# Two norms in a row folded into one: both weights on the input, one joint factor at the drain

**Profiler page.** How to read it: one execution, slowest core, us unless ns; L and a number is a source line. 1 busy time by engine, 2 the same in 40 slices (tenths; PEclk the granted TensorE clock), 3 DMA queues, 4 the chain that set the end, 5 groups by cost and what they waited for, 6 DMA issues and landing times.

```text
span 3172.2 us, 37428 instructions
## 1 busy us (share of the span) xinstructions
PE 3022.0 (95%) x13606; PEld 2470.2 (78%) x13606; DVE 1592.8 (50%) x1835; ACT 1208.7 (38%) x1599; POOL 528.1 (17%) x517
## 2 busy tenths in 40 slices
PE   7999988889999999799999889999999998999998
PEld 6888876768788887588888668888888886788886
DVE  6665356387566634633336844333333436843323
ACT  5553242359555523422223243222323225632221
POOL 1111010235311101211101111110111102511110
PEclk9999999889999999899999999999999999999999
DMA  4322331100122222222222112222322232222222
GB/s 159 104 95 77 105 123 69 53 14 1 54 93 95 91 91 89 77 94 104 81 98 88 54 40 99 100 85 92 106 102 93 83 103 93 80 93 101 93 88 76
DMA packets 47162, 272.63 MB, mean 86 GB/s; under 512 B 5936, under 2 KB 7776, under 8 KB 24800
## 3 DMA queue, kind: packets, MB, share of 16 engines
q1 hardware_dynamic: 47072, 271.42, 24.7%
HBM read 269.29 MB, written 2.11 MB: 86 GB/s over the span
## 4 chain that ended last, share of the span: by engine, by line
PE 86%; DVE 6%; ACT 3%; issue 2%; POOL 2%; DMA 1%; SPq 0%; POOLq 0%; DVEq 0%; ACTq 0%
PE bank L465 27%; PE bank L466 26%; PE bank L467 26%; PE bank L752 1%; DVE w_lo L1568 1%; ACT probs L1285 1%; POOL sq_sum L2331 1%; PE bank L889 1%; PE bank L478 0%; PE bank L664 0%; DVE rs L1574 0%; DVE cy L2032 0%; PE bank L768 0%; PE bank L767 0%; DVE rc L2205 0%
## 5 line engine op out<-in xcount | busy, mean ns | idle before, releaser
L465 PE MATMUL bank<-h_hi,w_hi 128*128 128x512 f32 x2624 | 1037.4, 395 | 46.0 <-DVE h_lo L1580 23.8
L466 PE MATMUL bank<-h_lo,w_hi 128*128 128x512 f32 x2624 | 1027.0, 391 | 0.0
L467 PE MATMUL bank<-h_hi,w_lo 128*128 128x512 f32 x2624 | 1026.8, 391 | 0.0
L1568 DVE TENSOR_TENSOR w_lo<-w_raw,w_hi 128x2048 fp32r<-128x2048 f32 (+2 forms) x282 | 576.7, 2045 | 580.1 <-ACT w_hi L1040 579.4
L465 PEld LDWEIGHTS bank<-h_hi,w_hi 128*128 128x128 f32 x2624 | 496.2, 189 | 163.6 <-issue 39.2
L1040 ACT ACTIVATE w_hi<-w_raw 128x2048 fp32r<-128x2048 f32 (+2 forms) x282 | 474.8, 1684 | 334.7 <-PE bank L467 306.4
L466 PEld LDWEIGHTS bank<-h_lo,w_hi 128*128 128x128 f32 x2624 | 496.4, 189 | 106.4 <-issue 3.9
L467 PEld LDWEIGHTS bank<-h_hi,w_lo 128*128 128x128 f32 x2624 | 495.7, 189 | 104.7
L465 PE MATMUL bank<-act_hi,w_hi 128*128 128x512 f32 x1056 | 411.7, 390 | 7.3 <-DVE hid L1694 4.7
L467 PE MATMUL bank<-act_hi,w_lo 128*128 128x512 f32 x1056 | 410.9, 389 | 0.0
L466 PE MATMUL bank<-act_lo,w_hi 128*128 128x512 f32 x1056 | 410.8, 389 | 0.0
(11 more groups left out here) (324 smaller groups left out, 2901.2 us busy)
## 6 DMA issues: line engine op xcount, KB each, us to landing
w_raw<-in_w_up SPq DMA_DIRECT2D x132, 1024.0 KB, 4.9
w_raw<-in_w_down SPq DMA_DIRECT2D x96, 704.0 KB, 4.1
w_raw<-in_w_wout SPq DMA_DIRECT2D x12, 1024.0 KB, 4.9
w_raw<-in_w_ple SPq DMA_DIRECT2D x16, 640.0 KB, 3.9
w_raw<-in_w_ein SPq DMA_DIRECT2D x6, 1024.0 KB, 4.9
w_raw<-in_w_kproj SPq DMA_DIRECT2D x4, 1024.0 KB, 4.8
w_raw<-in_w_qproj SPq DMA_DIRECT2D x4, 1024.0 KB, 4.9
w_raw<-in_w_ogate SPq DMA_DIRECT2D x4, 1024.0 KB, 4.8
```

Of the source, the lines that this page charges most:

```text
L465: pe.matmul(out, wh, mh, start=first, stop=False)
L466: pe.matmul(out, wh, ml, start=False, stop=False)
L467: return pe.matmul(out, wl, mh, start=False, stop=final)
L1568: dve.tensor_tensor(w_lo[j % 2][:, 0:n], w_raw[j % 2][:, 0:n], w_hi[j % 2][:, 0:n].bitcast(F32), ALU.subtract).then_inc(w_lo_done, 1)
```

**Timings so far.**

- median of 3 runs: 3171.48 us (3171.16 to 3171.92)
- the profiled execution, its own time: 3174.03 us
- its span: 3172.2 us
- mean granted TensorE clock: 0.977
- TensorE busy: 3022.0 us, 95% of the span
- VectorE busy: 1592.8 us, 50%
- ScalarE busy: 1208.7 us, 38%
- GpSimd busy: 528.1 us, 17%
- read from HBM: 269.29 MB, 86 GB/s over the span

**Task.**

```
def rmsnorm(x, g):
    return x * rsqrt(mean(x * x, axis=-1) + EPS) * g          # EPS = 1e-6

# end of the first half
gate = sigmoid(rmsnorm(x, norm_ple[1]) @ ple_gate[1])
x = x + gate * (p[1] @ ple_proj[1])
x = rmsnorm(x, norm_final)
# start of the second half
h = x + 0.5 * (silu(n @ wg) * (n @ wu)) @ wd                  # n = rmsnorm(x, norm_ffn1_2[0])
```

**Modification.** Let y be x before the first half's final norm, g1 and g2 the two norms' weights. The first norm makes z = y * g1 / sqrt(mean(y^2) + eps), the second n = z * g2 / sqrt(mean(z^2) + eps). Put together, n = y * g1 * g2 / sqrt(mean((y * g1)^2) + eps * mean(y^2) + eps^2). So:

- h_hi and h_lo of up2 are made from y with the product of both weights (`gain_two`), by `hi_of_two` and `lo_of_two`. The first four chunks (`EARLY`) have buffers of their own (`g_hi`, `g_lo`) and are made inside ple1; the other four are made after ple1's last matmul, which still reads h_hi.
- Inside ple1 ScalarE takes two squares of each chunk, y^2 and (y * g1)^2 (`squares_of_both`), and GpSimd adds both, into `sq_sum` and `sq_sum_two`.
- `stats_of_both` makes three products with constant matrices behind up2's first segment: ones x sq_sum_two and eps x sq_sum into one bank, ones x sq_sum into another. `roots_of_both` takes both roots, `factors_of_both` the reciprocal of the joint one, which drains up2.
- z itself, the residual of the layer, is made by `final_one` (one reciprocal, eight products in place) behind tiles 0, 1 and 20 of up2's VectorE work: 2, 3 and 3 chunks.
- The bodies of ple1 are written out for ScalarE and VectorE instead of looped.

```diff
+EARLY = 4
+FINAL_ONE = {0: range(0, 2), 1: range(2, 5), NF - 2: range(5, ND)}
...
+            def stats_of_both(stage):
+
+                pe.wait_ge(fold_set, 2)
+                pe.wait_ge(sq_added, 9 * (PREP_OF[stage] + 1))
+                pe.matmul(bank[STAT][:], ones[:], sq_sum_two, start=True, stop=False)
+                pe.matmul(bank[STAT][:], eps_ones[:], sq_sum[:], start=False, stop=True).then_inc(stat_done, 1)
+                pe.matmul(bank[CONV_A][:], ones[:], sq_sum[:], start=True, stop=True).then_inc(stat_done, 1)
...
+            def squares_of_both(m):
+
+                at = 9 * PREP_OF["final1"] + 2 * m
+                act.wait_ge(x_ready, x_before("final1") + m + 1)
+                act.wait_ge(sq_added, at + 1)
+                act.activation(sq[:], x[:, m], ACT.Square).then_inc(sq_done, 1)
+                act.wait_ge(sq_added, at + 2)
+                act.activation(silu_g[:], x[:, m], ACT.Square, scale=col("final1", m)).then_inc(sq_done, 1)
+
+            def hi_of_two(m):
+
+                if m == 0:
+                    act.wait_ge(fold_set, 3)
+                act.activation(input_of(2, m)[0], x[:, m], ACT.Copy, scale=gain_two[:, m:m + 1]).then_inc(h_hi_done, 1)
+
+            def roots_of_both():
+
+                n = PREP_OF["final1"]
+                act.wait_ge(stat_done, n + 1)
+                act.activation(rs[:], bank[STAT][:], ACT.Sqrt, bias=eps_two[:, 0:1], scale=1.0 / D).then_inc(root_done, 1)
+                act.wait_ge(stat_done, n + 2)
+                act.activation(rs_one[:], bank[CONV_A][:], ACT.Sqrt, bias=eps[:, 0:1], scale=1.0 / D).then_inc(root_done, 1)
...
                         act.wait_ge(acc_free, FREE0[stage] + 2 * m + 1)
                         act.activation(ple_t[:, u], ple_t[:, u], ACT.Sigmoid).then_inc(sig_done, 1)
+                        if l == 1:
+                            squares_of_both(m)
+                            if m < EARLY:
+                                hi_of_two(m)
+                            continue
                         wait_x(nxt, m)
                         square(nxt, m)
-                pairs(act, ND // 2, body)
+                if l == 1:
+                    for i in range(ND // 2):
+                        body(i)
+                else:
+                    pairs(act, ND // 2, body)
...
                 elif stage == "final1":
-                    root("final1")
-                    for m in range(ND):
-                        prepare("up2", m)
+                    act.wait_ge(seg_done, SEGS_BEFORE[J0["ple1"] + ND])
+                    for m in range(EARLY, ND):
+                        hi_of_two(m)
...
+                        if n == 2 and isinstance(i, int) and f in FINAL_ONE:
+                            final_one(FINAL_ONE[f])
...
+            def lo_of_two(m):
+
+                hi, lo = input_of(2, m)
+                dve.wait_ge(h_hi_done, H_COUNT["up2"] + m + 1)
+                dve.scalar_tensor_tensor(out=lo, in0=x[:, m], scalar=gain_two[:, m:m + 1], in1=hi.bitcast(F32), op0=ALU.mult,
+                                         op1=ALU.subtract).then_inc(h_lo_done, 1)
...
+            def final_one(chunks):
+
+                n = PREP_OF["up2"]
+                if chunks[0] == 0:
+                    dve.wait_ge(root_done, n + 1)
+                    dve.reciprocal(rs_one[:], rs_one[:]).then_inc(rs_done, 1)
+                dve.wait_ge(rs_done, n + 1)
+                for m in chunks:
+                    dve.wait_ge(h_hi_done, H_COUNT["up2"] + ND)
+                    dve.wait_ge(h_lo_done, H_COUNT["up2"] + ND)
+                    dve.scalar_tensor_tensor(out=x[:, m], in0=x[:, m], scalar=col("final1", m), in1=rs_one[:], op0=ALU.mult,
+                                             op1=ALU.mult).then_inc(x_ready, 1)
...
+                if l == 1:
+                    dve.memset(eps_two[:], EPS * EPS).then_inc(fold_set, 1)
+                    dve.memset(eps_ones[:], EPS).then_inc(fold_set, 1)
+                    one, two = VC["final1"], VC["ffn2"]
+                    dve.tensor_tensor(gain_two[:], vec[:, one:one + ND], vec[:, two:two + ND], ALU.mult).then_inc(fold_set, 1)
+                    dve.wait_ge(fold_set, 3)
...
                         split_w(j0 + u + 1 if not isinstance(i, int) else j0 + m + 1, j0 + m + 2)
+                        if l == 1 and 1 <= m <= EARLY:
+                            lo_of_two(m - 1)
                         dve.wait_ge(seg_done, s0 + 2 * m + 1)
...
                 elif stage == "final1":
-                    final("final1", "final1", x_ready, x_before("up2"))
-                    for m in range(ND):
-                        split_x("up2", m)
+                    for m in range(EARLY, ND):
+                        lo_of_two(m)
...
+            def squares_of_both():
+
+                clear("final1")
+                pool.memset(sq_sum_two, 0.0).then_inc(sq_added, 1)
+                done, added = ND * PREP_OF["final1"], 9 * PREP_OF["final1"]
+                for m in range(ND):
+                    pool.wait_ge(sq_done, done + 2 * m + 1)
+                    pool.wait_ge(sq_added, added + 2 * m + 1)
+                    pool.tensor_tensor(sq_sum[:], sq_sum[:], sq[:], ALU.add).then_inc(sq_added, 1)
+                    pool.wait_ge(sq_done, done + 2 * m + 2)
+                    pool.wait_ge(sq_added, added + 2 * m + 2)
+                    pool.tensor_tensor(sq_sum_two, sq_sum_two, silu_g[:], ALU.add).then_inc(sq_added, 1)
```

More of the change, by code:

```diff
@@ L271, in build @@
         with ExitStack() as part:
+            beyond_act = sb("beyond_act", [P, 2 * NF * T], to=part)
+            g_hi = sb("g_hi", [P, EARLY, T], F32R, to=part)
+            g_lo = sb("g_lo", [P, EARLY, T], F32R, to=part)
+            rs_one = sb("rs_one", [P, T], to=part)
+            eps_ones = sb("eps_ones", [P, P], to=part)
+            eps_two = sb("eps_two", [P, 1], to=part)
+            gain_two = sb("gain_two", [P, ND], to=part)
+        with ExitStack() as part:
             e_hi = sb("e_hi", [P, ND, T], F32R, to=part)
@@ L365, in build, with input_of @@
         out_ready, stored = sem("out_ready"), sem("stored")
+        fold_set, sq_sum_two = sem("fold_set"), hid[:, 1]
+        def input_of(n, k):
+            return (g_hi[:, k], g_lo[:, k]) if n == 2 and k < EARLY else (h_hi[:, k], h_lo[:, k])
         y_of = [hid[:, 0], hid[:, 1], sq[:], silu_g[:], taps_in[:, 0, PAD:], taps_in[:, 1, PAD:], hid[:, 0], hid[:, 1]]
@@ L491, in body @@
                                     pe.wait_ge(h_lo_done, H_COUNT[stage] + k + 1)
-                                mm = three(bank[2 * u + g][:], *tile_of(slot, g * ND + k), h_hi[:, k], h_lo[:, k],
+                                mm = three(bank[2 * u + g][:], *tile_of(slot, g * ND + k), *input_of(n, k),
                                            k == 0, k == ND - 1)
@@ L495, in body @@
                             if isinstance(i, int) and 2 * f + g == (1 if n == 0 else 0):
-                                stats(stage)
+                                (stats_of_both if n == 2 else stats)(stage)
                 pairs(pe, NF // 2, body, peel=1)
@@ L1010, in _ @@
                     attention()
-                elif stage == "final1":
-                    stats("final1")
                 elif stage == "ein":
@@ L1117, in body @@
                             split_w(j0 + f + 1)
-                            if f == 0:
+                            if f == 0 and n == 2:
+                                roots_of_both()
+                            elif f == 0:
                                 root(stage)
@@ L1688, in body @@
                         if isinstance(i, int) and f == 0:
-                            norm_factors(stage)
+                            if n == 2:
+                                factors_of_both()
+                            else:
+                                norm_factors(stage)
                         dve.wait_ge(seg_done, s0 + 2 * f + 1)
@@ L1715, in down, with factors_of_both @@
                 pairs(dve, ND // 2, body)
+            def lo_of_two(m):
[3 more added lines that the diff above has]
+                                         op1=ALU.subtract).then_inc(h_lo_done, 1)
+            def factors_of_both():
+                n = PREP_OF["final1"]
+                dve.wait_ge(root_done, n + 1)
+                dve.reciprocal(rs[:], rs[:]).then_inc(rs_done, 1)
+                dve.wait_ge(rs_done, n + 1)
+            def final_one(chunks):
+                n = PREP_OF["up2"]
+                if chunks[0] == 0:
+                    dve.wait_ge(root_done, n + 1)
+                    dve.reciprocal(rs_one[:], rs_one[:]).then_inc(rs_done, 1)
+                dve.wait_ge(rs_done, n + 1)
+                for m in chunks:
[3 more added lines that the diff above has]
+                                             op1=ALU.mult).then_inc(x_ready, 1)
             def ple(l):
@@ L1736, in body @@
                         add_to_x(nxt, m, ple_t[:, u], 1.0)
```

(10 more changed lines are left out.)

**Outcome.** Run time stayed within half a per cent, down by 0.34%.

The changed kernel takes 3160.79 us (median of 7 runs, 3157.67 to 3162.92) against 3171.48 us before (7 runs, 3170.92 to 3173.24): 10.7 us less, a ratio of 0.9966 with a 95% interval of 0.9954 to 0.9977. The forecast was 3161.6 us and 9.9 us less. The profiled execution took 3160.79 us with a span of 3159.0.

A forecast was written before the change was run, and what follows sets the result against it. TensorE, busy 95% of the span, bounds the kernel, idling at the seam behind ple1. Segment 2's end moves from 1332.0 to 1322.1, with 8.6 us given back inside ple1: 3171.5 - 9.9 = 3161.6 us, range 3153.0 to 3166.5.

The forecast's parts named there:

- The place and the sign: Seam between the halves, behind ple1: TensorE busy only 16.8 of 37 us; the change gains 9.9 us there.
- The loop in ple1: Ple1, drain to next drain: additions lengthen the 6.31 us loop to 8.42 or 7.74, giving back 8.6 us.
- the wait of w_lo for GpSimd: Ple1: w_lo waits for GpSimd's sums, 0.2 us in tiles 0 to 3 and 6, 0.8 in tiles 4 and 5.
- The seam: Behind ple1: last drain at 1303.1, TensorE gap of 3.1 us before chunk 4, segment 2 ends at 1322.1.
- The clock: Up2's first segment: half clock follows TensorE's 3.1 us gap; gain 9.9 us, or 11.3 were the clock held.
- What I costed at nothing: Up2 and set-up: second root and reciprocal, eight products, three set-up instructions and transfers fit under cover, costing 0.
- final_one's cover: Up2's VectorE work: 2 us of cover behind tile 0, 3 behind tile 1, likewise in tile 20.
- the four early chunks: Ple1: chunks 0 to 3 of up2's input made ready early; their hi adds 0.63 us, lo 0.65, in four tiles each.
- Ple1 absorbs it all: Rival, ple1: additions fit under TensorE's 6.80 us per tile; gain 18.5 us, 3153.0; chance 0.12.
- No waits between VectorE and GpSimd, or the clock held: Rival, ple1 and seam: last drain at 1300.5, shorter seam; gain 13 or 15 us, 3156.5 to 3158.5; chance 0.17.
- the small gain: Rival: w_lo waits 1.1 us in seven tiles, or three fp32 products at half clock; 3165 to 3170; chance 0.13.

The follow-up runs named there:

- the short second sum: Changed kernel with GpSimd's second sum of each chunk over 16 of 512 columns: ple1's first to last drain 54.33 us, first drain to segment 2's end 72.5.
- the short square: Changed kernel with GpSimd's second sum and ScalarE's second square both over 16 columns: first to last drain 51.43 us, to segment 2's end 69.4.
- the other order: Changed kernel; in ple1 w_hi directly behind the sigmoid ahead of the squares, w_lo then lo_of_two behind the addition to x: 3151.99 us, ratio 0.9934.
- the run with both orders: Changed kernel; in ple1 w_hi directly behind sigmoid, w_lo then lo_of_two behind addition to x; hi of chunks 4 to 6 ahead of last squares: 3148.54 us.
- the gap filled: Changed kernel plus 16 unused matmuls between chunks 3 and 4 of up2's first segment: first drain to segment 2's end 73.23 us.
- the kernel before with the other order: Kernel before, no folding, ple1 bodies written out, w_hi directly behind the sigmoid, w_lo behind the addition to x: first to last drain 47.60 us, to segment 2's end 84.32.

**Why the prediction was right, and where its terms were off.**

**The place and the sign.** The serial stretch behind ple1 was the only place where TensorE stood idle near the change, and it is where the time came from. Between the same two points the forecast was 86.65 - 9.9 = 76.7 us, measured 75.7.

**The loop in ple1: right in kind, too large by 2.2 us.** I forecast 8.6 us lost there; it was 55.53 - 49.09 = 6.4. The term that was mis-sized most, by 1.4 of the 2.2, is the wait of w_lo for GpSimd. I counted 0.2 in the tiles with hi_of_two and in the last, and 0.8 in two: together 2.6. The loops of 8.10 hold nothing of it (6.31 + 0.61 + 0.61 + 0.66 is 8.19 already), the two of 7.43 hold 0.6 each, as the short second sum showed: together 1.2. The other 0.8 is spread over the seven loops, each 0.1 shorter than my terms without the wait (8.22, 6.94 and 8.36 against 8.10, 6.82 and 8.26). An overlap of 0.1 us is no wait. That the additions stand in a loop, and that engines which are half idle hide nothing there, was shown from both sides: the short square took 2.9 us out, the other order everything.

**The Trainium skill's rule** ("GPSIMD Engine Reference", Specifications: GpSimd contends with VectorE instructions that have two SBUF inputs) held, but for an overlap of 0.1 us, which cost nothing. w_lo and h_lo waited where a sum had 0.75 us and more to go, and with the second sum shortened the wait was gone. A drain, whose one input lies in PSUM, did not wait: in the run with both orders the drain at 1292.14 and the sum at 1292.49 overlap by 0.34 us and take 0.69 and 1.28, as when alone.

**The seam: too short by 1.2 us.** From the last drain to the end of segment 2 I had 1322.1 - 1303.1 = 19.0, measured 1318.39 - 1298.21 = 20.2. I let h_lo of chunk 4 slip in ahead of the second sum. It met that sum, so TensorE restarted 6.7 us behind the last drain instead of 5.8. The other three came in time. From the restart to the end it took 0.2 us more than in my sum.

**The clock.** Half clock behind the gap was forecast and came, and it lasted past all four chunks. Its price I had as 11.3 - 9.9 = 1.4 us; with the gap filled it was 2.5. In my sum TensorE at full clock would have waited for the last h_lo, 3.1 us behind that of chunk 4. In the trace the last came 2.0 us behind it, so that TensorE alone sets that stretch, and the clock weighs in full. That it was half clock for all twelve matmuls was in part luck: behind the same wait of 3.7 us the run with lo_of_two behind the drain had full clock for five of them.

**What I costed at nothing.** final_one's cover behind tile 0, forecast 2, is 2.3; behind tile 1, forecast 3, it is 4.0 (w_lo is ready at 1336.17, TensorE ends tile 2 at 1340.15). The set-up instructions and the transfers show nowhere: the first drain lies in the usual place (a cost below the 2.9 us by which that place varies would not show there), and with loops at 6.80 TensorE never waits for weights.

**What I took for a gain and was none.** I listed the four early chunks among what the change takes away, and their hi and lo among what it adds, and never set one against the other. With none early the result is the same within 0.4 us. The gain was that of the folding, less what its additions cost in ple1.

**The rivals.** "Ple1 absorbs it all" was wrong for this order and right for another one with the same work: 47.60. What decided was the order, not the amount. "No waits between VectorE and GpSimd, or the clock held" was wrong in both halves, since the waits and half clock are there, but its ple1 (1300.5 - 1245.38 = 55.1) lies nearer the measured 55.5 than my 57.7: the waits in ple1 were worth 1.2 us, not 2.6. Of "the small gain" nothing came, neither a full wait in each tile nor three products at half clock (they took 2.7 us, forecast 2.6).

The two mis-sized terms have opposite signs, 2.2 and 1.2 us, so the sum (9.9 against 10.9) came out closer than its terms, by luck.

**What to carry to other kernels.**

When work is added to engines that a share calls half idle, look for the loop that runs through them: follow one tile from its drain back to its drain, add what stands between in program order, and compare with the bound engine's time per tile (here 6.31 against 6.80, a cover of half a microsecond). If it exceeds, move what nobody waits for behind what somebody waits for before judging the change: here the same work cost 6.4 us in one order and nothing in the other. And test a prefetch against its own cost; four chunks made early in that loop were worth nothing. What they are worth in the other order, where they are made in idle time, no run shows, as none was made there without them.

**What the runs showed of the hardware that I had not expected.**

- A VectorE instruction with two SBUF inputs that starts 0.1 us before the end of a GpSimd sum pays nothing (1.49 us), one that starts 0.75 before pays 0.6 (2.10). And it goes the other way too: in the run with both orders GpSimd's sum at 1289.58, wanted while VectorE made w_lo (1289.09 to 1291.38), shows 2.95 us instead of 1.30.
- Waits of TensorE of much the same length were not answered alike. Behind 3.7 us, half clock (0.43 us per matmul) was there at once in the changed kernel and lasted for 12 matmuls, but came at the sixth matmul in the run with lo_of_two behind the drain. Behind 2.7, 2.5 and 2.8 us (short second sum, short second square too, other order in ple1) it came at the fifth, the third and the first matmul. Behind 3.8 us, in the kernel before with the other order, the next product still ran at full clock. The waits of 0.7 to 1.9 us in these runs were followed by full clock.
- The same kernel differs by up to 7 us between executions (the kernel before: 3166.82 to 3173.96 in nine). 2.7 of it can be seen ahead of the change, in the place of the first drain. Changes of a microsecond had to be read from the trace, between two points that lie close on both sides of them.
